# Head norm and rotation per 512-column group in a projection stage

**Profiler page.** How to read it: one execution, slowest core, us unless ns; L and a number is a source line. 1 busy time by engine, 2 the same in 40 slices (tenths; PEclk the granted TensorE clock), 3 DMA queues, 4 the chain that set the end, 5 groups by cost and what they waited for, 6 DMA issues and landing times.

```text
span 4078.9 us, 44453 instructions
## 1 busy us (share of the span) xinstructions
PE 3017.4 (74%) x16270; PEld 1478.8 (36%) x16270; DVE 2569.1 (63%) x6439; ACT 527.0 (13%) x1589; POOL 1093.7 (27%) x1166
## 2 busy tenths in 40 slices
PE   6997999999988666666666666666666666666655
PEld 2546999988844222122212222212222222211111
DVE  2653444443237677777777777777777777777765
ACT  1222333341011000000000000000000000000000
POOL 1320000000000333333333333333333333333332
PEclk8998999999999888888888888888888888888877
DMA  5112122224563999999999999999999999999998
GB/s 216 61 42 88 65 80 70 76 84 176 192 231 114 372 419 418 410 412 415 412 407 416 411 416 410 415 407 416 414 412 413 414 413 411 413 408 417 412 416 348
DMA packets 218131, 1278.75 MB, mean 314 GB/s; under 512 B 27444, under 2 KB 49188, under 8 KB 79750
## 3 DMA queue, kind: packets, MB, share of 16 engines
q0 software_dynamic: 152064, 1107.36, 66.2%
q1 hardware_dynamic: 65848, 168.54, 11.5%
HBM read 1237.05 MB, written 40.80 MB: 313 GB/s over the span
## 4 chain that ended last, share of the span: by engine, by line
DMA 32%; PE 20%; issue 7%; POOL 5%; DVE 3%; ACT 0%; DVEq 0%; POOLq 0%; ACTq 0%
DMA rows<-in_uv,ids 32%; PE acc_peer L1984 12%; PE ps_h_spread L1972 7%; POOL rows L1921 5%; DVE rows L2025 2%; PE ps_query L1456 1%; DVE dots L2025 0%; PE ps_scores L1478 0%; PE ps_query L1464 0%; ACT qT_p L1493 0%; DVE acc_peer L2054 0%; DVE x_now L2056 0%; DVE pair_scores L1543 0%; DVEq L2036 0%; DVE top_keys L1541 0%
## 5 line engine op out<-in xcount | busy, mean ns | idle before, releaser
L2025 DVE CUSTOM_DVE_ANT_0 rows<-rows,ps_h_spread 128x1024 f32<-128x1024 f32 x1056 | 1280.7, 1220 | 661.7 <-DMA rows<-in_uv,ids 387.5
L1921 POOL DMA_INDIRECT rows<-in_uv,ids x1056 | 997.5, 945 | 1735.9 <-PE acc_peer L1984 1479.6
L1972 PE MATMUL ps_h_spread<-h_now,ident 32*128 32x512 f32 x4224 | 704.4, 740 | 908.6 <-DVE dots L2025 903.5
L1984 PE MATMUL acc_peer<-rows,coef_spread 128*32 128x512 f32 x4224 | 791.7, 890 | 1.7 <-DVE coef_spread L2042 1.7
L1972 PEld LDWEIGHTS ps_h_spread<-h_now,ident 32*128 32x128 f32 x4224 | 181.7, 201 | 1234.0 <-DVE dots L2025 1167.2
L1984 PEld LDWEIGHTS acc_peer<-rows,coef_spread 128*32 128x32 f32 x4224 | 145.0, 143 | 575.9 <-issue 439.5
L812 PE MATMUL conv_bank<-hi_part,w_hi 128*128 128x352 f32 x960 | 317.5, 331 | 9.3 <-DVE w_lo L805 9.3
L1456 PE MATMUL ps_query<-wide,h2T_now 128*128 128x256 f32 (+1 forms) x1152 | 322.8, 408 | 1.5 <-DMA h2T_now<-h2T_d 1.5
L812 PE MATMUL conv_bank<-hi_part,w_lo 128*128 128x352 f32 x960 | 308.7, 322 | 0.0
L812 PE MATMUL conv_bank<-h_lo,w_hi 128*128 128x352 f32 x960 | 308.5, 321 | 0.0
L1456 PEld LDWEIGHTS ps_query<-wide,h2T_now 128*128 128x128 f32 (+1 forms) x1152 | 203.3, 193 | 268.7 <-issue 242.7
(11 more groups left out here) (211 smaller groups left out, 3179.6 us busy)
## 6 DMA issues: line engine op xcount, KB each, us to landing
w_raw<-in_w_units SPq DMA_DIRECT2D x56, 512.0 KB, 3.8
rows<-in_uv,ids POOLq DMA_INDIRECT x1056, 11.1
w_ada_late<-in_w_ada SPq DMA_DIRECT2D x16, 1024.0 KB, 7.2
gates_d<-gate_tanh SPq DMA_DIRECT2D x16, 528.0 KB, 2.6
gate<-gates_d SPq DMA_DIRECT2D x16, 528.0 KB, 4.1
w_qkv<-in_w_qkv SPq DMA_DIRECT2D x3, 2048.0 KB, 14.9
h2T_d<-h2T SPq DMA_DIRECT2D x9, 512.0 KB, 4.4
h2T_now<-h2T_d SPq DMA_DIRECT2D x9, 512.0 KB, 7.8
```

Source lines behind the costliest of these rows:

```text
L1921: nc.gpsimd.indirect_dma_start(ring[r][:], None, d["uv"], bass.IndirectOffsetOnAxis(ap=top.idsT[t % 2][:, n:n + 1], axis=0)).then_inc(land ...
L1972: mm = nc.tensor.matmul(psB[g % 2][:, c * HALF:(c + 1) * HALF], bc(ident[at:at + NS, col:col + 1], [NS, P]), h2[t % 2][at:at + NS, c * HAL ...
L1984: mm = nc.tensor.matmul(acc[NS * i:NS * i + NS, c * HALF:(c + 1) * HALF], spread[q % 4][:, i, :], ring[(G * q + i) % R][:, D + c * HALF:D ...
L2025: nc.vector.tensor_tensor_reduce(ring[r][:, 0:D], ring[r][:, 0:D], psB[g % 2][:], 1.0, 0.0, ALU.mult, ALU.add, a[q % 2][:, i:i + 1]).then_ ...
```

**Timings so far.**

| | us |
|---|---|
| runs | 4080.1 (median of 3; 4076.75 to 4080.53) |
| profiled execution, span | 4078.9 |
| projection stage: first transpose to last store issued | 46.3 to 332.6 |
| PE busy | 3017.4 (74%) |
| DVE busy | 2569.1 (63%) |
| POOL busy | 1093.7 (27%) |
| ACT busy | 527.0 (13%) |

**Reference program.**

```python
h = rms_norm(x, norm1) * (1 + sc1) + sh1
z = h @ w_in                                  # the first 1536 columns are q (16 heads), k (4), v (4), 64 wide
q = rope(rms_norm(q.reshape(bsz, s, N_HEADS, HEAD_DIM), q_norm), pos)
k = rope(rms_norm(k.reshape(bsz, s, N_KV_HEADS, HEAD_DIM), k_norm), pos)
v = v.reshape(bsz, s, N_KV_HEADS, HEAD_DIM)
...
# rms_norm: x * rsqrt(mean(x * x) + EPS) * gain, per head
# rope:     [x1 * cos - x2 * sin, x2 * cos + x1 * sin], x1 and x2 the halves of a head
```

**Modification.** Squares, sums, the power, the norm and the rotation are done for each group of 512 product columns (8 query heads, 8 query heads, 4 key heads) after that group's product is moved. All semaphores of this chain count three per tile. The slots change: groups 0 and 1 are started within their own tile, and group 2 in the next. The second transpose of a tile waits for the third group by itself.

```diff
+    COLS = slice(0, 512), slice(512, 1024), slice(1024, QKW)
+    HEADS = slice(0, 8), slice(8, NH), slice(NH, NQK)
...
-                if c == 0 and n:
-                    act.wait_ge(qkv_read, n)
+                if n:
+                    act.wait_ge(qkv_read, 3 * (n - 1) + c + 1)
...
-                    if q == 0 and n:
-                        square_qk(n - 1)
...
                     if q in (4, 8, 11) and n < NX:
-                        move_qkv(n, (4, 8, 11).index(q))
+                        c = (4, 8, 11).index(q)
+                        move_qkv(n, c)
+                        square_qk(n, c)
...
                     if q == 0 and n:
-                        head_rms_of(n - 1)
+                        head_rms_of(n - 1, 2)
+                    if q == 6 and n < NX:
+                        head_rms_of(n, 0)
+                    if q == 10 and n < NX:
+                        head_rms_of(n, 1)
...
-                    if n >= 2:
-                        dve.wait_ge(psT_full, use_of["k", n - 1])
...
+                if n >= 2:
+                    dve.wait_ge(psT_free, use_of["k" if c == 2 else "q", n - 1])
...
                     if q == 0 and n:
-                        sum_squares(n - 1)
-                    if q == 1 and n:
-                        norm_heads(n - 1)
-                    if q == 3 and n:
-                        rope(n - 1)
+                        rope(n - 1, 1)
+                        sum_squares(n - 1, 2)
+                    if q == 2 and n:
+                        norm_heads(n - 1, 2)
+                        rope(n - 1, 2)
+                    if q == 5 and n < NX:
+                        sum_squares(n, 0)
+                    if q == 8 and n < NX:
+                        norm_heads(n, 0)
+                        rope(n, 0)
+                    if q == 9 and n < NX:
+                        sum_squares(n, 1)
+                    if q == 11 and n < NX:
+                        norm_heads(n, 1)
...
                     if q == 6 and n >= 2:
-                        pe.wait_ge(roped, n)
+                        pe.wait_ge(roped, 3 * n - 1)
                         turn([qk[:, j * P:(j + 1) * P] for j in range(0, 8)], use_of["q", n - 1])
                     if q == 8 and n >= 2:
+                        pe.wait_ge(roped, 3 * n)
                         turn([qk[:, j * P:(j + 1) * P] for j in range(8, 12)], use_of["k", n - 1])
```

More of the change, by code:

```diff
@@ L329, in load_tables @@
                 if n:
-                    sp.wait_ge(roped, n)
+                    sp.wait_ge(roped, 3 * n)
                 sp.dma_start(cos[r, :], d["cos"][dram_rows(n), :]).then_inc(rope_loaded, 16)
@@ L379, in _ @@
                     if q == 4 and n == NX:
-                        sp.wait_ge(roped, NX)
+                        sp.wait_ge(roped, 3 * NX)
                         sp.dma_start(d["win_k_p"].rearrange("p (g e) -> p g e", e=HD), qk[:, NH * HD:].rearrange("p (g c e) -> p g c e", c=2, e=HD)[:, :, 0, :]).then_inc(win_stored, 16)
@@ L383, in _ @@
                         sp.wait_ge(v_kept, 1)
-                        sp.wait_ge(roped, 1)
+                        sp.wait_ge(roped, 3)
                         for b in range(DEC_B):
@@ L444, in move_qkv, with square_qk @@
                 nc.scalar.activation(qkv[r, c * 512:(c + 1) * 512], psQ[(3 * n + c) % 2][r, :], ACT.Copy).then_inc(qkv_moved, 1)
-            def square_qk(n):
+            def square_qk(n, c):
                 r = slice(0, rows_of(n))
-                act.wait_ge(qkv_moved, 3 * (n + 1))
+                act.wait_ge(qkv_moved, 3 * n + c + 1)
                 if n:
-                    act.wait_ge(roped, n)
-                nc.scalar.activation(sq[r, :], qkv[r, 0:QKW], ACT.Square).then_inc(qk_squared, 1)
+                    act.wait_ge(roped, 3 * (n - 1) + c + 1)
+                nc.scalar.activation(sq[r, COLS[c]], qkv[r, COLS[c]], ACT.Square).then_inc(qk_squared, 1)
             def move_q(n):
@@ L527, in keep_h, with head_rms_of @@
                 nc.gpsimd.tensor_tensor(h_lo[:, :, cols], part, h_hi[:, :, cols].bitcast(F32), ALU.subtract).then_inc(h_kept, 1)
-            def head_rms_of(n):
-                r = slice(0, rows_of(n))
-                hold(pool, qk_summed, n + 1)
+            def head_rms_of(n, c):
+                r, hs, g = slice(0, rows_of(n)), HEADS[c], 3 * n + c
+                hold(pool, qk_summed, g + 1)
                 if n:
[L533 to L536, removed]
+                    hold(pool, qkv_read, g - 2)
+                nc.gpsimd.tensor_scalar(rsh[r, hs], ssh[r, hs], 1.0 / HD, EPS, ALU.mult, ALU.add).then_inc(head_rms_step, 1)
+                hold(pool, head_rms_step, g + 1)
+                nc.gpsimd.tensor_tensor(rsh[r, hs], rsh[r, hs], half[r, hs], ALU.pow).then_inc(head_rms, 1)
             rms(0)
@@ L554, in _ @@
         def _(dve):
-            heads = lambda t, r: t[r, 0:QKW].rearrange("p (n e) -> p n e", e=HD)
+            heads = lambda t, r, c: t[r, COLS[c]].rearrange("p (n e) -> p n e", e=HD)
             def make_h(n):
@@ L565, in make_h, with sum_squares @@
                 nc.vector.tensor_tensor(h[r, :], h[r, :], shift[r, :], ALU.add).then_inc(h_ready, 1)
-            def sum_squares(n):
-                r = slice(0, rows_of(n))
-                dve.wait_ge(qk_squared, n + 1)
+            def sum_squares(n, c):
+                r, g = slice(0, rows_of(n)), 3 * n + c
+                dve.wait_ge(qk_squared, g + 1)
                 if n:
-                    dve.wait_ge(head_rms_step, n)
-                nc.vector.tensor_reduce(ssh[r, :], heads(sq, r), AX, ALU.add).then_inc(qk_summed, 1)
@@ L574, in norm_heads @@
-            def norm_heads(n):
-                rows = rows_of(n)
-                r = slice(0, rows)
-                dve.wait_ge(head_rms, n + 1)
-                dve.wait_ge(qk_summed, n + 1)
-                nc.vector.tensor_tensor(heads(sq, r), heads(qkv, r), bc(rsh[r, :].unsqueeze(2), [rows, NQK, HD]), ALU.mult).then_inc(qkv_read, 1)
-                if n == 0:
-                    dve.wait_ge(gain_loaded, 16)
-                dve.wait_ge(qkv_read, n + 1)
-                nc.vector.tensor_tensor(sq[r, :], sq[r, :], gain[r, :], ALU.mult).then_inc(gained, 1)
@@ L585, in rope @@
[L585 to L601, removed]
-                else:
-                    if n >= 2:
-                        dve.wait_ge(psT_full, use_of["k", n - 1])
-                    twice = lambda t: bc(t[r, QW:QKW].rearrange("p (g e) -> p g e", e=HD).unsqueeze(2), [rows, NKV, 2, HD])
-                    st.did(nc.vector.tensor_tensor(qk[r, 0:QW], sq[r, 0:QW], rot[r, 0:QW], ALU.add))
-                    nc.vector.tensor_tensor(qk[r, QW:].rearrange("p (g c e) -> p g c e", c=2, e=HD), twice(sq), twice(rot), ALU.add).then_inc(roped, 1)
@@ new lines, in sum_squares, with norm_heads @@
+                    dve.wait_ge(head_rms_step, g - 2)
+                nc.vector.tensor_reduce(ssh[r, HEADS[c]], heads(sq, r, c), AX, ALU.add).then_inc(qk_summed, 1)
+            def norm_heads(n, c):
+                rows, g = rows_of(n), 3 * n + c
+                r, hs = slice(0, rows), HEADS[c]
+                dve.wait_ge(head_rms, g + 1)
+                dve.wait_ge(qk_summed, g + 1)
+                nc.vector.tensor_tensor(heads(sq, r, c), heads(qkv, r, c), bc(rsh[r, hs].unsqueeze(2), [rows, hs.stop - hs.start, HD]), ALU.mult).then_inc(qkv_read, 1)
+                if g == 0:
+                    dve.wait_ge(gain_loaded, 16)
+                dve.wait_ge(qkv_read, g + 1)
+                nc.vector.tensor_tensor(sq[r, COLS[c]], sq[r, COLS[c]], gain[r, COLS[c]], ALU.mult).then_inc(gained, 1)
@@ new lines, in rope @@
+            def rope(n, c):
+                rows, g, hn = rows_of(n), 3 * n + c, HEADS[c].stop - HEADS[c].start
+                r = slice(0, rows)
+                st = Steps(dve, rope_step, base=3 * g)
+                dve.wait_ge(rope_loaded, 32 * (n + 1))
+                dve.wait_ge(gained, g + 1)
+                tab = lambda t: bc(t.unsqueeze(1), [rows, hn, t.shape[1]])
+                H2 = HD // 2
+                st.did(nc.vector.tensor_tensor(heads(rot, r, c)[:, :, 0:H2], heads(sq, r, c)[:, :, H2:HD], tab(sin[r, 0:H2]), ALU.mult))
+                st.did(nc.vector.tensor_tensor(heads(rot, r, c)[:, :, H2:HD], heads(sq, r, c)[:, :, 0:H2], tab(sin[r, H2:HD]), ALU.mult))
+                st.wait()
+                st.did(nc.vector.tensor_tensor(heads(sq, r, c), heads(sq, r, c), tab(cos[r, :]), ALU.mult))
+                st.wait()
+                if n == 0:
+                    nc.vector.tensor_tensor(qk_s[r, COLS[c]], sq[r, COLS[c]], rot[r, COLS[c]], ALU.add).then_inc(roped, 1)
+                    return
+                if n >= 2:
+                    dve.wait_ge(psT_free, use_of["k" if c == 2 else "q", n - 1])
+                if c < 2:
+                    nc.vector.tensor_tensor(qk[r, COLS[c]], sq[r, COLS[c]], rot[r, COLS[c]], ALU.add).then_inc(roped, 1)
+                else:
```

(7 more changed lines are left out.)

**Estimate beforehand.** The prediction took TensorE to set the projection stage's time, except where it waits for rotated heads. Waits and clock and tail summed to 17 + 5 + 12 = 34 us, giving 4046 us, range 4036 to 4060.

**Effect.** Faster: a run takes 0.58% less time than it did.

The changed kernel took 4053.3 us (median of 5 runs, 4053.0 to 4056.2), against 4076.75 us for the kernel before on the same chip (5 runs): a ratio of 0.9942, interval 0.993 to 0.9954, so 19 to 29 us faster. In a later comparison, with 13 runs, the kernel before had a median of 4078.8 us. The profiled executions are 26.8 us apart (spans 4078.9 and 4052.1), and the last store of the projection stage is issued 26.35 us earlier (332.60 and 306.25). So the gain arises in this stage and reaches the end whole.

The account below looks back on a forecast made before the run.

Parts of the forecast that it names:

- The tail: End of the projection stage, last move to last store: 20.5 us before, last store near 320.5 instead of 332.6, 12 us gained.
- the last power: In the stage's tail, for the four key heads left: falls from 3.54 us to about 0.7, by columns.
- each VectorE pass: In the stage's tail, on the four key heads left: falls from 1.49 us to about 0.35.
- The waits between tiles: TensorE's waits for rotated heads in the projection stage, prompt tiles and sample rows: 12 + 5 = 17 us gained.
- The three waits of the prompt tiles: TensorE's waits before the prompt tiles' transposes, the stage's tail not counted: expected to vanish, 12.0 us.
- TensorE's wait for the rotated heads of the sample rows: Before the sample rows' transposes in the projection stage: 5.2 us, expected to vanish nearly.
- The clock: TensorE's clock, lowered by the waits in the projection stage: about 1.5 us regained per wait, 5 us together.
- the longest wait: Longest of the three prompt-tile waits: its stretch was granted 0.86; some 25 us at 0.14 less is 3.5 us.
- its way to the other side: Three round trips per tile, in order with sample attention, delay TensorE 4 us or more in nine tiles: 4084 us; slower 0.02.
- Its ground for leaving it out of the sum: VectorE has room for the shorter passes in the projection stage: 10.8 of 25 us were busy.

**Why the prediction was right, and what its sum missed.**

**The outcome.** The kernel is faster because the head work of a tile now runs under the products of the same tile. TensorE no longer waits for rotated heads between tiles, and the stage's tail after the last product is short. In the profiles the last move of products comes 15.3 us earlier (312.12 to 296.81), and the tail behind it is 11.0 us shorter (20.48 to 9.44): 26.3 us. By medians it is 23.4 us, 4076.75 to 4053.3. The forecast was 34 us, to 4046: 17 of waits between tiles, 5 of clock, 12 of tail.

**Most of what pays is the early start.** With the work split by groups, but all sums, powers, norms and rotations still behind the tile's last product, the kernel took 4071.0 us against 4078.8 us before, only 7.8 us less. Starting the last tile's groups early on top took it to 4060.0 us, and doing so for all tiles to 4053.3 us.

**The tail: forecast 12 us, measured 11.0.** The prediction let the last power fall from 3.54 us to 0.7 and each VectorE pass from 1.49 us to 0.35, by columns. They took 1.01 and 0.42 us. The key heads were finished 7.6 us after the last move, where 6.6 us were forecast. The rest of the tail went as laid out: the query transposes were already over.

**The waits between tiles: forecast 17 us, measured 15.1.** The three waits of the prompt tiles vanished (12 us). TensorE's wait for the rotated heads of the sample rows was to vanish nearly and fell only from 5.2 to 2.1 us. The chain there starts late: the first group's sum is done at 61.3 us, but GpSimd's list has the norm of a later input tile first, whose squares are done at 65.3, and so it begins the power at 67.7. Its copy and subtraction then hold up VectorE; with these moved to another slot the wait was 1.2 us.

**The clock: forecast 5 us, measured about 8.** The same matmul can be found in both traces, and how far the changed kernel is ahead there shows what each place gave:

| start of the product in TensorE's list | before, us | after, us | ahead by |
|---|---|---|---|
| before the sample rows' wait | 79.25 | 80.07 | -0.8 |
| behind the sample rows | 98.77 | 93.69 | 5.1 |
| behind tile 1's transposes | 128.42 | 118.79 | 9.6 |
| behind the new wait | 145.58 | 143.17 | 2.4 |
| before tile 6's transposes | 249.17 | 246.75 | 2.4 |
| behind tile 6's transposes | 279.44 | 269.54 | 9.9 |
| behind tile 7's transposes | 306.77 | 291.45 | 15.3 |

The -0.8 us stem from the start, which the change doesn't touch: the first products ran 9.8 us in place of 8.7, and 8.4 to 9.8 us over the traces of all six kernels. The four places with waits gave 5.9, 4.6, 7.5 and 5.4 us: 23.4 in all, of which 15.1 are the waits. The other 8.3 us are products and transposes that ran at a lower clock behind each wait: granted 0.67, 0.83, 0.72 and 0.74 from the end of each wait to the product in the table, and 1.00 in all four places afterwards. The forecast had taken its price from the longest wait as 0.14 of a 25 us stretch, 3.5 us, and then counted 1.5 us per wait without a reason given. That stretch, with 5.4 us of waiting in it, gave 2.1 us of clock, the other two waits between prompt tiles 1.6 and 1.9; the largest part, 2.8 us, came behind the wait of the sample rows.

**The step that failed: a new wait, 7.2 us, that the sum left out.** The table loses 7.2 us in one place. TensorE waited 4.7 us before the transposes of the sample attention's second set of probabilities, and about 2.5 us more went with the clock, granted 0.53 in the 6 us that followed. The prediction had named the mechanism, sample-attention steps delayed by the new round trips, only as its way to the other side, at 4 us in each of nine tiles. Its ground for leaving it out of the sum, that VectorE was busy for 10.8 of 25 us before, says nothing of what GpSimd does in the slots that the passes move to. The wait came once: in the next tile TensorE has more sample work before the same point (27.7 us from its input transposes to that point, against 25.8), and VectorE, which caught up during the wait, has placed the output 26.9 us behind these transposes, against 30.4. With that term the sum is 23.4 - 7.2 - 0.8 + 11.0 = 26.4 us, the measured profile difference of the stage. That the forecast came no further off is in part luck: the clock term, 3.3 us too small, makes up for nearly half of the 7.2 us.

**Why VectorE was late there.** Two causes add up, and each was changed by itself:

- The change puts VectorE's norm and gain of the first group beside GpSimd's copy and subtraction of the transposed input. Before the new wait the two passes took 1.50 and 2.72 us, 0.69 each elsewhere. With the copy and subtraction moved to another slot they took 0.69 each in all tiles, the wait fell from 4.7 to 1.9 us, and the kernel took 4048.5 us.
- VectorE's list put the placing of the attention output behind a rotation and a sum. With the placing put first, it came 2.4 us earlier relative to the normalisation of the probabilities, the wait was gone, and the kernel took 4049.2 us. Some 2.3 us of the wait went by luck: TensorE came to that point later in this run.

By their ends, the long instructions don't run slowly but take turns: the gain began at 120.37 beside a subtraction that ended at 122.53, and ended at 123.09, 0.56 us later, where the whole pass takes 0.69 us elsewhere. The Trainium skill, page "SBUF — State Buffer", section "Who interferes with whom", says that VectorE and GpSimd share a port pair under an exclusive lock, and that a VectorE instruction with two SBUF inputs contends with a GpSimd instruction that reads SBUF. This case's trace agrees: 2.72 us for a 0.69 us pass.

**What stays open.** The two changed orders move the last store by 4.7 and 4.8 us, but their timed intervals (0.991 to 0.994) overlap that of the changed kernel (0.993 to 0.9954) a little; the traces carry this point, not the medians. How much the order gains without the late arrival of TensorE was not measured by itself, and a run with both together was not made.

**What to carry to other kernels.**

When a chain is cut into groups to start it early, look up what each engine does in the slots it moves into, not only whether there is room: VectorE had room here, yet its passes beside GpSimd's took 1.50 and 2.72 us in place of 0.69. A wait of TensorE can cost more than its length, since the clock behind it may fall as well (4.7 us of waiting, 7.2 us lost); behind the 2.1 us wait of the sample rows it stayed at 1.00. After a split, put the steps on which another engine waits ahead of those with slack.

**What the runs showed of the hardware that was not expected.**

- GpSimd's power doesn't shrink with its columns in full: 3.54 us for 20, 1.64 for 8 undisturbed, 1.01 for 4. A straight line through them is about 0.38 us plus 0.16 us per column (an estimate from these rows). Rows matter little: over 32 rows, 20 columns also took 3.54 us.
- VectorE's pass of two inputs took 1.49 us for 1280 columns, 0.69 for 512 and 0.42 for 256: about 0.15 us of each is fixed (estimated from these three).
- Hold-ups between VectorE and GpSimd go both ways: the power of 8 columns took 2.62 us beside a VectorE pass, 1.64 elsewhere.
